# Attention stage: the order in which a pair of heads takes its eight query tiles

### What does this kernel compute?

```python
o_a = dilated_mixture_attention(qa, ka, va)      # heads 0 to 7
o_b = causal_block_attention(q, k, v)            # heads 8 to 15
return jnp.concatenate([o_a, o_b], axis=-1) @ w_out
# per head and block of 128 queries:
#   p = softmax(q_block @ k[:block_end].T + mask);  o_block = p @ v[:block_end]
```

### What was edited?

The tiles of a pair are taken as 0, 7, 1, 6, 2, 5, 3, 4 in place of 0 to 7. The second edit keeps the wait for a pair's operands at its first step. All counts of semaphores follow from the list of steps.

```diff
     PAIRS = (HA + HB) // 2
-    STEPS = [(p, t) for p in range(PAIRS) for t in range(NT)]
+
+    STEPS = [(p, t) for p in range(PAIRS) for n in range(NT // 2) for t in (n, NT - 1 - n)]
...
             def scores(s):
                 p, t = STEPS[s]
-                if t == 0:
+                if s % NT == 0:
                     pe.wait_ge(loaded[p % 2], until[p])
```

### What does the profiler show before the change?

One profiled execution on the slowest core, in us unless ns is written; L12 is line 12 of the kernel. 1 busy time (PEld: TensorE's weight loads), 2 busy tenths in 40 slices (PEclk: granted clock), 3 DMA queues, 4 the chain that ended last, 5 costly groups with the idle time before them and its releaser, 6 DMA issues. The chain is left out here.

```text
span 3032.7 us, 41256 instructions
## 1 busy us (share of the span) xinstructions
PE 2703.4 (89%) x13762; PEld 2169.1 (72%) x13762; DVE 1934.9 (64%) x2473; ACT 1635.2 (54%) x1859; POOL 727.1 (24%) x598
## 2 busy tenths in 40 slices
PE   7997999988999999939999987776998799999992
PEld 6885566756888877827888865565787588888872
DVE  5335766337888888855235326666553688888885
ACT  4235877326888888744223212323122488888883
POOL 0000000003344333420000007877000134443340
PEclk9998999998999999959999998888999899999996
DMA  4325110146999999843224214332212599999995
GB/s 146 89 47 156 36 43 22 49 155 242 375 376 374 376 372 370 305 149 102 79 92 119 86 70 142 108 110 76 104 42 90 202 389 385 374 375 369 372 363 204
DMA packets 314506, 601.62 MB, mean 198 GB/s; under 512 B 32776, under 2 KB 101920, under 8 KB 314272
## 3 DMA queue, kind: packets, MB, share of 16 engines
q1 hardware_dynamic: 289504, 554.03, 52.3%
q0 software_dynamic: 19136, 33.61, 3.0%
q10 hardware_dynamic: 5760, 12.59, 1.1%
HBM read 549.78 MB, written 86.00 MB: 210 GB/s over the span
## 5 line engine op out<-in xcount | busy, mean ns | idle before, releaser
L2295 DVE TENSOR_TENSOR moe_w_low<-moes_raw,moe_w_high 128x2048 fp32r<-128x2048 f32 x384 | 868.3, 2289 | 160.0 <-ACT moe_w_high L2224 159.4
L2224 ACT ACTIVATE moe_w_high<-moes_raw 128x2048 fp32r<-128x2048 f32 x384 | 724.9, 1916 | 116.3 <-PEq L150 56.0
L2091 POOL COPY moe_pick<-moes_tokens 128x1 int32 (+1 forms) x64 | 89.8, 1403 | 595.0 <-PE moe_px L2140 594.1
L174 PE MATMUL moe_pg<-moe_w_high,moe_x_high 128*128 128x512 f32 x512 | 205.7, 402 | 3.9 <-DVE moe_x_low L2345 3.9
L174 PE MATMUL moe_py<-moe_w_high,moe_h_high 128*128 128x512 f32 x512 | 209.0, 408 | 0.0
L1808 POOL MEMSET moes_xg<- 128x1024 f32 x4 | 3.7, 963 | 852.4 <-POOLq L157 852.4
L174 PE MATMUL moe_pu<-moe_w_high,moe_x_high 128*128 128x512 f32 x512 | 204.3, 399 | 0.0
L176 PE MATMUL moe_pg<-moe_w_high,moe_x_low 128*128 128x512 f32 x512 | 201.9, 394 | 0.0
L176 PE MATMUL moe_py<-moe_w_high,moe_h_low 128*128 128x512 f32 x512 | 201.1, 393 | 0.0
L176 PE MATMUL moe_pu<-moe_w_high,moe_x_low 128*128 128x512 f32 x512 | 200.7, 392 | 0.0
L175 PE MATMUL moe_pg<-moe_w_low,moe_x_high 128*128 128x512 f32 x512 | 200.5, 392 | 0.0
(11 more groups left out here) (383 smaller groups left out, 6466.0 us busy)
## 6 DMA issues: line engine op xcount, KB each, us to landing
moes_raw<-in_w_gate SPq DMA_DIRECT2D x128, 1024.0 KB, 12.0
moes_raw<-in_w_up SPq DMA_DIRECT2D x128, 1024.0 KB, 12.4
moes_raw<-in_w_down SPq DMA_DIRECT2D x128, 1024.0 KB, 12.1
sproj_raw<-in_w_in_ssd SPq DMA_DIRECT2D x40, 512.0 KB, 4.2
comb_rows<-Y SPq DMA_DIRECT2D x32, 512.0 KB, 8.7
XC<-sproj_c SPq DMA_DIRECT2D x24, 512.0 KB, 5.0
HN<-plan_hn SPq DMA_DIRECT2D x16, 512.0 KB, 3.2
Z<-sproj_z SPq DMA_DIRECT2D x32, 256.0 KB, 2.4
```

What stands on the lines that cost most here:

```text
L174: nc.tensor.matmul(out, lh, rh, start=start, stop=False)
L2091: nc.gpsimd.tensor_copy(pick[a][:, :], M.tokens[:, bass.ds(b, 1)]).then_inc(picked[a], 1)
L2224: nc.scalar.activation(wh[c % SPLIT_SLOTS][:, :], M.raw[j][:, :], ACT.Copy).then_inc(w_high, 1)
L2295: nc.vector.tensor_tensor(wl[j][:, :], M.raw[c % RAW_SLOTS][:, :], bits(wh[j][:, :]), ALU.subtract).then_inc(w_low, 1)
```

### How long did it take before?

| what | value |
|---|---|
| profiled execution, its own time | 3034.5 us |
| span of the profile | 3032.7 us |
| TensorE matmul busy, whole span | 2703.4 us (89%) |
| VectorE busy | 1934.9 us (64%) |
| ScalarE busy | 1635.2 us (54%) |
| GpSimd busy | 727.1 us (24%) |
| mean granted TensorE clock | 0.947 |
| in 265 to 540 us, where the attention stage computes: PE, PEld, DVE, ACT busy | 257.61, 172.94, 188.51, 216.91 us |

### What was predicted before the run?

It took a two-step loop through tiles 7, 6, 5 and 4 to set the attention stage's pace, with TensorE nearly full before. It summed 3035 + 30 - 3 to about 3061 us, 8 times in 10 between 3034 and 3086.

### What happened to the run time?

Change in run time: +0.75%.

The kernel takes 3056.11 us (median of four runs, 3055.22 to 3061.66) against 3034.64 us of before in the same measurement: ratio 1.0075, 95% interval 1.0058 to 1.0093, so 21.5 us slower. The profiled execution is the slowest of the four, 3061.66 us, with a span of 3059.8 us.

The account below looks back on a forecast made before the run.

Parts of the forecast that it names:

- the drain: End of the attention stage: a tile of 5 blocks drains instead of one of 8, giving back 2 to 3 us.
- the loop of the large tiles: Attention stage: tiles 7, 6, 5, 4 on one two-step loop set the pace; 24 to 32 us more.
- The base: Attention stage before the change: a latent pair takes 34.00 us, TensorE busy for 32.91 of them.
- likewise: Attention stage, windowed pairs: they lengthen like latent ones, which go from 34 to about 37 us.
- the way to the other side: Attention stage: unseen loop slack, small tiles fill TensorE's waits, two thirds of 31.5 us go, 3014 us; chance of faster 0.14.

### Why was the prediction right, and where its sum was not?

The prediction said: TensorE is nearly full before; the new order puts tiles 7, 6, 5 and 4 on one loop over two steps (TensorE's transposes of a large tile, the scores of the next large one, its masks on VectorE, its exponentials and divisions on ScalarE, and its transposes again), which then sets the pace; 3 to 4 us more for each pair, 24 to 32 in all; 2 to 3 us back at the drain; 3061 us. The time was 3056.11 us, 21.5 us slower than before (ratio 1.0075, 1.0058 to 1.0093).

**The main cause is the loop of the large tiles.** At the full clock a pair of windowed heads went from 32.08 to 34.34 us and a latent one from 34.97 to 36.74: 4 times 2.26 and 4 times 1.77, 16 us. In the trace the chain closes without slack, and TensorE's matmuls are the same. What grew is TensorE's wait for ScalarE's divisions in front of a large tile's transposes: over the stage from 10.5 to 26.1 us, in a windowed pair from 1.4 to 4.2 us, in a latent one from 1.1 to 2.2. With the order 0, 4, 1, 5, 2, 6, 3, 7, where neighbours in a pair differ by at most four, but the large ones still on one parity (every second step), pairs took 34.70 and 36.85 us, so it is not the jump from 0 to 7. A copy added to ScalarE's small steps cost a latent pair nothing. Taking the small neighbour's copy off the loop, by letting VectorE mask head 1 first, took 1.24 us off a latent pair, where it took 0.77 us off one with the order of before. (The kernel gained 11 and 3.6 us by it; part of the 11 is clock.)

**Not settled** is why windowed pairs are as slow with two large tiles on either parity (0, 7, 6, 1, 2, 5, 4, 3: 34.30 us, against 36.02 in latent pairs). By the trace, TensorE's wait for the divisions halved there, from 4.2 to 2.1 us, and the scores' wait for the masks of the step before grew from 0.9 to 2.0; that wait was not tested by itself. So in latent pairs the parity is shown to matter, by 0.7 us of 1.8, and the other 1.1 us did not come back by it; in windowed pairs the loop is read from the trace only.

**What the prediction got wrong is the size of that term.** It allowed 3 to 4 us a pair, and it was 1.8 to 2.3. For latent pairs the loop itself was sized well: 10.9, 9.9, 8.8 and 7.7 us for the trips to tiles 7, 6, 5 and 4, where the trace has 9.87, 9.52, 9.11 and 8.23 (from transposes to transposes), 36.7 us in all. The base was not, since I took a window of 34.00 us for a pair that takes 34.97. For windowed pairs I wrote "likewise", but their scores of tile 6 take 1.77 us against 3.17 in latent ones, the trips 9.38, 9.00, 8.26 and 7.71 us, and the pair 34.34 us. The path was also another one: I had both divisions on it. In the trace the second division has time to spare, because the transposes of head 1 wait for the bank that VectorE's copy of head 0 frees; four copies of 0.3 us before that division, 1.2 us in all, made a latent pair 0.36 us longer. The sum also has a slip: 3035 + 30 - 3 is 3062.

**One reading was wrong.** I took 31.5 us for what TensorE lacks in the stage. These are waits of its weight loads, which run beside the matmuls. The matmuls were busy 257.61 of the 275 us before, so 17.4 us were idle, 10.5 of them in wait for the divisions. A gain of two thirds of 31.5 us, the way to the other side that I weighed, was more than there was to win.

**What it left out is the clock.** TensorE, nearly idle while ScalarE divides tile 7, was at half its clock at its return or within 1 us of it in three of the pairs after the first, which were 1.4 to 2.8 us longer than their like, 6.0 us together in that profile. With the gap filled by transposes that nothing reads, all these pairs were at the full clock, 5.6 of the 6.0 us were gone and 1.3 us of the first pair too, and the kernel took 3050.68 us (1.0035 to 1.0068 times before; this overlaps the changed kernel's interval, so it is the pairs that show it). The granted clock was 1.00 in both kinds of pair before, so no row showed a price for a longer gap; the longer wait that the loop implies should still have raised the question. The Trainium skill, TensorE: Matmul & The Clock Gate, Part 1, says that the throttled state is the default and that activity releases it. This case's trace agrees: 0.50 after the gap, 1.00 when the work has gone on for a while, and 1.00 throughout when the gap is filled. Neither says why the fourth pair, with the same gap, kept 1.00.

**The drain was right.** A last tile of five blocks instead of eight: the last pair with its drain is 0.8 us shorter though the pair itself is 1.8 us longer, so about 2.6 us back.

The sum in the profile of the changed kernel, its slowest execution: 16.1 for the loop, 6.9 for the clock (what the filled gap took away), 3.0 that were not taken apart (2.6 in the first pair, which starts at half the clock in both kernels, and 0.45 in the fifth), less 2.6 at the drain, 23.4 of the stage's 23.5 us. How the 21.5 us of the median divide is not known. The direction and the mechanism were foreseen; that the time lay within 5 us was luck in part, because a loop term too large, 30 us for 16, stood in for a clock term that was missing.

### What carries over to other kernels?

In a software pipeline over alternating buffers, each engine's fixed order closes loops over two steps. A list of steps that alternates large and small puts all large ones on the same loop, and an even load from step to step does not help when that loop is longer than the busiest engine's work; list the loop's links and sum them for each parity before changing an order. Taking a link out gave as much here (3045.14 us, with head 1 masked first) as the order with two large tiles on either parity (3044.97 us), without touching the order. But look at what the moved instruction now stands in front of: scores moved ahead of the last transposes made the kernel 41 us slower than the change alone (3097.38 us), since VectorE's next mask waited behind a copy of those transposes.

### What did the runs show of the hardware?

A gap can cost twice: in the second pair TensorE came back at 0.50 of its clock, for more than 6 us, after 0.70 us of work in the 3 us from 309 to 312. Not every gap did it: the fourth pair has the same gap of 1.61 us before tile 7's transposes and the same 0.70 us of work from 382 to 385, and kept 1.00. Twelve transposes in each gap removed every such stretch from 280 us on, at no cost to the pairs.

A TensorE that was busy for 97% of a pair still had a wait worth taking: its matmuls filled 33.88 of 34.97 us in a latent pair of before, and 33.92 of 34.20 us once masks came earlier. The Trainium skill, Perfetto Trace Analysis, Identifying the Most-Contended Engine, says that matmul busy time is no good measure of how near a kernel is to its limit, and points to the matmul work done as a share of the peak and to the weight loads. No run here bears that out or goes against it: no pair became shorter than its matmuls' busy time, and the weight loads were busy 23.55 of 34.97 us, 67%.
